# Hybrid decoder layer: order of work in the gates' recurrences and in the mLSTM chunk loop

## The edit

ScalarE computes the exponential and the logarithm of the forget gates ahead of the query and key evictions. On TensorE, the first query and key products, the query and key products of block (1, 0) and the gate projection of chunk 0 stand between the recurrences' small products. ScalarE's eviction of z and o becomes two functions, in the new order. In the chunk loop the scores of the next chunk come behind the query and key products. `order` follows.

```diff
     order += [(n, h) for h in range(4) for n in ("q", "kf")]
-    order += [(n, 4) for n in ("q", "kf")]
-    order += [(n, c) for c in range(2) for n in ("k", "v", "z", "o")]
+    order += [("q", 4), ("kf", 4), ("z", 0), ("k", 0), ("v", 0), ("o", 0), ("k", 1), ("v", 1), ("z", 1), ("o", 1)]
...
             pe.transpose(out=ps[4][:, 128:256], in_=gsp[:, 1, :], identity=ident).then_inc(g_p, 1)
-            for h in range(4):
-                front_block(0, h)
+            front_block(0, 0)
+            front_block(0, 1)
             pe.wait_ge(g_v, 4)
             pe.matmul(ps[4][:, 256:257], lhsT=m1c, rhs=rows[:, 3, 127:128], start=True, stop=True,
                       skip_group_check=True).then_inc(g_p, 1)
+            front_block(0, 2)
+            front_block(0, 3)
             pe.wait_ge(g_v, 8)
             pe.matmul(ps[4][0:1, 384:512], lhsT=rows[:, 4, 127:128], rhs=ident, start=True, stop=True,
                       skip_group_check=True).then_inc(g_p, 1)
+            front_block(1, 0)
+            front_gate(0)
             pe.wait_ge(g_v, 13)
...
             t.then_inc(g_p, 1)
-            front_block(1, 0)
-            for c in range(2):
-                front_kv(c)
-                front_gate(c)
-                front_out(c)
+            front_kv(0)
+            front_out(0)
+            front_kv(1)
+            front_gate(1)
+            front_out(1)
             scores(0)
             for c in range(NT):
                 attend(c)
                 update(c)
+                if c < NT - 5:
+                    front_block((c + 5) // 4, (c + 5) % 4)
                 if c + 1 < NT:
                     scores(c + 1)
-                if c < NT - 5:
-                    front_block((c + 5) // 4, (c + 5) % 4)
...
-            def front_gates(c):
+            def front_gate(c):
                 if c >= 8 and c % 4 == 0:
                     act.wait_ge(l_y, c - 4)
                 evac(("z", c), zsb[(c // 4) % 2][:, c % 4, :], AF.Silu)
+
+            def front_out(c):
                 if c >= 3:
                     act.wait_ge(l_hs, c - 2)
                 evac(("o", c), tgb[c % 3][:].rearrange("p h d -> p (h d)"), AF.Tanh, 0.5)
 
             act.wait_ge(m_xcv, 4 * NB)
-            for h in range(4):
-                front_block(0, h)
 
             act.wait_ge(g_v, 3)
             act.activation(out=LF, in_=GFr, func=AF.Exp, bias=col(0), scale=-1.0).then_inc(g_a, 1)
             act.wait_ge(g_a, 1)
             act.activation(out=LF, in_=LF, func=AF.Ln, bias=1.0).then_inc(g_a, 1)
+            for h in range(4):
+                front_block(0, h)
+            front_block(1, 0)
             act.wait_ge(g_p, 5)
...
-            front_block(1, 0)
-            for c in range(2):
-                front_keys(c)
-                front_gates(c)
+            front_gate(0)
+            front_keys(0)
+            front_out(0)
+            front_keys(1)
+            front_gate(1)
+            front_out(1)
...
                 if c < NT - 2:
-                    front_gates(c + 2)
+                    front_gate(c + 2)
+                    front_out(c + 2)
```

## The computation

```python
x_cv = silu(conv(x_m))                          # 4 heads x 128
q, k = x_cv @ wq_m, x_cv @ wk_m;  v = x_m @ wv_m   # per head
gates = concat(q, k, v) @ w_if + b_if           # i_pre, f_pre: 4 + 4 a token
log_f = log_sigmoid(f_pre);  b = cumsum(log_f in a chunk of 128)
# per chunk, with running stabiliser m, memory C, n:
d = b[t] - b[s] + i[s]  (s <= t);  m_t = max(b[t] + m, max_s d)
s_qk = (q . k) * exp(d - m_t)
h = (s_qk @ v + exp(b + m - m_t) * C q) / max(|den|, exp(-m_t))
C, n, m = decayed and updated by k, v of the chunk
h = sigmoid(o_m) * h;  y_m = (head_layernorm(h) + skip * x_cv) * silu(z_m)
```

## The kernel as it stood

| what | value |
|---|---|
| time, median of 3 runs | 1669.52 us (1668.99 to 1671.1) |
| the profiled execution's own time | 1671.18 us |
| its span, slowest core | 1669.6 us (cores 1660.0 to 1669.6) |
| TensorE matmul busy | 1382.8 us, 83% |
| ScalarE busy | 984.4 us, 59% |
| VectorE busy | 849.1 us, 51% |
| mean granted TensorE clock | 0.956 |

### Its profile

The page is one execution under the profiler, slowest core; times in us unless marked ns, Lnnn a source line. Parts: engine busy times, 40 slices in busy tenths (PEclk is TensorE's granted clock), DMA queues, the critical chain, the costliest instruction groups (busy, mean ns, idle before and its releaser), DMA issues. The chain is left out here.

```text
span 1669.6 us, 34683 instructions; the slowest of 8 cores (1660.0 to 1669.6 us)
## 1 busy us (share of the span) xinstructions
PE 1382.8 (83%) x11364; PEld 777.5 (47%) x11364; DVE 849.1 (51%) x2353; ACT 984.4 (59%) x1592; POOL 184.3 (11%) x259
## 2 busy tenths in 40 slices
PE   1356858888849999989998999989995999729998
PEld 1233324545425555555565556655562444304443
DVE  2445948888844433364324533263313777605554
ACT  4774746666624677766775677756792666502222
POOL 2001003444440000100010000000001000010000
PEclk9998969999969999999999999999997999959999
DMA  9741000000041000200030000000002110075553
GB/s 215 211 139 11 1 1 1 2 2 2 2 38 15 2 2 2 27 2 2 2 27 2 2 2 2 2 2 2 2 2 26 14 14 1 1 151 190 203 205 147
DMA packets 46844, 69.66 MB, mean 42 GB/s; under 512 B 30160, under 2 KB 30288, under 8 KB 46672
## 3 DMA queue, kind: packets, MB, share of 16 engines
q1 hardware_dynamic: 14544, 52.34, 9.5%
q0 software_dynamic: 32128, 15.10, 8.1%
HBM read 65.75 MB, written 16.78 MB: 49 GB/s over the span
## 5 line engine op out<-in xcount | busy, mean ns | idle before, releaser
L989 ACT ACTIVATE pt<-psw 128x1024 bf16<-128x1024 f32 (+1 forms) x576 | 510.4, 964 | 178.7 <-PE psw L927 174.8
L944 PE MATMUL psw<-V,pt 128*128 128x129 bf16 x4224 | 343.7, 222 | 12.4 <-DVE osb L1042 6.2
L944 PEld LDWEIGHTS psw<-V,pt 128*128 128x128 bf16 x4224 | 242.2, 98 | 137.1 <-issue 132.0
L927 PE MATMUL psw<-qd,kd 64*128 64x512 bf16 (+3 forms) x1152 | 215.1, 368 | 6.2 <-ACT pt L989 2.8
L905 PE MATMUL psw<-hT,wd 128*128 128x512 bf16 x768 | 185.0, 386 | 15.2 <-POOL V L880 11.5
L366 PE MATMUL psw<-hT,wm_bf 128*128 128x512 bf16 x512 | 122.8, 385 | 12.4 <-ACT zs L559 9.5
L1160 PE MATMUL psw<-hT,wc 128*128 128x512 bf16 x512 | 123.9, 387 | 9.3 <-DMA wc<-w_in 8.5
L905 PEld LDWEIGHTS psw<-hT,wd 128*128 128x128 bf16 x768 | 71.8, 99 | 90.0 <-issue 22.9
L883 POOL TENSOR_TENSOR dsm<-dsm,dmhalf 128x4 f32<-128x4 f32 x32 | 32.3, 1008 | 734.6 <-DVE dsm L1069 734.6
L927 PEld LDWEIGHTS psw<-qd,kd 64*128 64x128 bf16 x1152 | 59.5, 93 | 98.0 <-issue 51.0
L182 PE MATMUL psw<-ident_bf,xn 128*128 128x128 bf16 x272 | 34.4, 306 | 82.3 <-ACT xn L137 82.3
(11 more groups left out here) (192 smaller groups left out, 2022.6 us busy)
## 6 DMA issues: line engine op xcount, KB each, us to landing
xt<-x SPq DMA_DIRECT2D x32, 512.0 KB, 4.8
hT<-x SPq DMA_DIRECT2D x32, 512.0 KB, 4.1
out<-hT SPq DMA_DIRECT2D x32, 512.0 KB, 2.9
wd<-w_in POOLq DMA_DIRECT2D x16, 256.0 KB, 10.5
wm_bf<-w_in POOLq DMA_DIRECT2D x8, 384.0 KB, 38.5
hT<-w_out POOLq DMA_DIRECT2D x12, 256.0 KB, 20.5
wkv_bf<-w_kv POOLq DMA_DIRECT2D x8, 256.0 KB, 16.2
wc<-w_in POOLq DMA_DIRECT2D x8, 256.0 KB, 8.5
```

Source lines behind the costliest of these rows:

```text
L927: x = pe.matmul(pair(s)[:, m, f:512], lhsT=kdb[h % 2][r, kb * 128:(kb + 1) * 128], rhs=qdb[(8 * h + g) % NQ][r, f:512], start=True, stop=T ...
L944: x = pe.matmul(ps[4 + a // 3][:, (a % 3) * 129:(a % 3 + 1) * 129], lhsT=ptb[s % NP][:, m, t * 128:(t + 1) * 128], rhs=V1b[h % 2][:, kb, : ...
L989: act.activation(out=ptb[s % NP][:, :, f:512], in_=pair(s)[:, :, f:512], func=AF.Exp).then_inc(d_exp, 1)
```

## Forecast, written ahead of the run

Chains between engines, not TensorE alone, were taken to set the pace in both places. Gates 6.9 us less about 2 us, net 5 us, plus loop 3.5 us made 8.5 us: 1661 us, range 1655 to 1665 us.

## Measured

Change in run time: -0.74%.

The changed kernel takes 1656.12 us (median of 4 runs, 1655.45 to 1659.42) against 1669.26 us for the kernel before (4 runs, 1668.07 to 1671.1). The ratio is 0.9926, 95% interval 0.9911 to 0.9941: 13.1 us less. The profiled execution took 1656.29 us. Some executions run in a slower state, with the cores of one die at a lower clock; every time and ratio from here on is of the others.

What follows compares the result with a forecast made beforehand.

Steps and rivals of the forecast that it cites:

- a sum of 8.5 us: Whole kernel: net 5 us from the gates plus 3.5 us from the chunk loop.
- both places: The gates' recurrences and the chunk loop, both chains between engines: net 5 us and 3.5 us.
- The chain of the gates: Gates' recurrences: with the exponential first, the serial chain of small operations starts about 3.9 us earlier.
- About 2 us were set against it: Gates: late gate projection and first output projection's wait behind the 1.28 us table load, against 6.9 us gained.
- The gate projection: Tail behind the gates' chain: the first gate projection leaves it, worth 3.03 us at the low clock.
- the 16 chunks: Chunk loop: query product, ScalarE's evictions and norm 0.22 us earlier; 16 chunks make 3.5 us.
- the 9: Chunk loop: the 9 times the transposes wait for VectorE's mask instead, where nothing is gained.
- the prediction's strongest way to a slower result: Chunk loop: worse phase with GpSimd's products, 17 us more, ending near 1678 us; chance of slower 0.05.
- the mask wait of 0.87 us: Chunk loop: transposes' wait for VectorE's mask, feared in all 29 chunks instead of 9, 17 us more.

## Review

### Why the prediction was right

The gain was predicted as a sum of 8.5 us, and 13.1 us came (1669.26 to 1656.12 us); the direction, both places and the mechanisms held, and two terms were too small; the time fell inside the stated range, near its lower end. The main cause of the result is two independent gains: the gates' stretch is 6.7 us shorter (28.0 to 21.3 us, mean of the cores) and the chunk loop 5.3 us (216.5 to 211.15 us). Run alone, the loop's part gave a ratio of 0.996 and the gates' part 0.9962, together, within their intervals, as much as the change's 0.9926. What is left, about 1 us, lies within the spread of the stages behind (1016.7 to 1026.1 us on single cores) and isn't assigned.

The chain of the gates was to start 3.9 us earlier with the exponential ahead of ScalarE's eight evictions. Right: the first scan, VectorE's first operation on the chain behind the logarithm, came 7.2 us behind the second gate transpose before and 3.3 us after. But this term doesn't stand alone. With only the exponential moved ahead, the gates' stretch fell by 2.3 us in all (ratio 0.9989), because the first small product then stood behind query and key products that waited for the evictions. The placement of the products is what lets the 3.9 us through.

About 2 us were set against it, for a delayed small product and for the table load in front of the output projection. Right: the part from the first scan to the transposes of the chain's rows grew by 0.8 us, and the wait for the table load is 1.05 us, 1.9 us in all.

The gate projection was to take 3.03 us, its time at half clock, out of the tail behind the transposes. This is the term that was mis-sized. The tail fell by 3.6 us net, 4.6 us without the new wait of 1.05 us. 3.0 us of it is the projection, as the prediction had it. Another 0.86 us are the first query and key products of the next block, which left the tail with it and stand in no term of the sum (they started at 238.79 and 239.22 us, the next product at 239.65 us). The remaining 0.7 us is the clock: the products that stayed ran faster, the transposes by 0.2 us and the first key and value products by 0.5 us. On the slowest core of the kernel before, the granted clock was 0.50 from 223 to 239 us and 0.53 to 243.4 us; on that of the changed one it is 1.00 from 231 us on, behind products without a break from 227 us. With the projection alone put back behind the transposes, the clock stayed at 0.50 until 240 us on the slowest core, the projection took 3.62 us instead of 1.89 us, and the gates took 23.65 us instead of 21.3 us on the mean of the cores. The full clock is likely with this order of work, not certain: in two further kernels with the same order in the gates, one with the old order in the loop and one with VectorE's mask moved, one core of eight each fell back to 0.50 between 237 and 240 us, and its gates took 24.4 to 24.5 us. The Trainium skill, "TensorE: Matmul & The Clock Gate", Part 1, says that the array's clock has two levels set by how busy the engine has been; the trace agrees, with granted clocks of 0.50 and 1.00 for the same product. A row's duration at half clock was the right price for taking that product away, but the row could not show that the same product, moved earlier, would speed up those that stayed.

In the chunk loop the query's eviction and ScalarE's norm were to come 0.22 us earlier in the 16 chunks where the norm ended the wait of TensorE's transposes, with nothing in the 9 where VectorE's mask of the next chunk's scores did: 3.5 us. The shift was right, the gain a chunk and the count were not. The value products' wait fell from 0.40 to 0.18 us, but the usual period fell only by 0.15 us, from 7.03 to 6.88 us, since VectorE's mask now ends the transposes' wait in 28 of 29 cases. With VectorE's mask also moved ahead of its state update the usual period became 6.81 us, and with the same move but the old order of the products it stayed at 7.03 us, which is the full 0.22 us. So 25 chunks at 0.15 us make 3.75 us; that this is near the 3.5 us of the sum is luck, a smaller gain in more chunks. The other 1.25 us of the 5.0 us that these 25 chunks gained come from the long chunks, 7.18 to 7.36 us on the profiled core, which have mostly vanished, and 0.4 us of the loop's 5.3 us from its first two chunks.

Those long chunks are the prediction's strongest way to a slower result, with the sign turned. It feared that a shorter chunk would meet GpSimd's products in a worse phase, so that the mask wait of 0.87 us comes in all 29 chunks. The mask did come to end 28 of 29 waits, but at 0.54 us each and in place of the norm's wait, 15.2 us of both against 14.4 us before; and the phase got better. VectorE and GpSimd in a long chunk of the kernel before, from the timelines of the two engines:

```profile
365.12 1.17 DVE L731 SCALAR_TENSOR_TENSOR sm<-sm 128x4 f32<-128x4 f32 x1
366.21 0.68 DVE L722 TENSOR_TENSOR Cn<-Cn,psw 128x516 f32<-128x516 f32 x1
```

```profile
365.11 1.16 POOL L338 TENSOR_TENSOR xmy<-hs,zs 128x512 bf16<-128x512 f32 x1
```

An operation on four columns ends 0.02 us behind GpSimd's product, after 1.17 us; its shortest record in this loop is 0.15 us. In a usual chunk of the changed kernel it comes earlier than that product, and ends 0.02 us behind the one that GpSimd does before:

```profile
340.21 1.04 POOL L315 TENSOR_TENSOR xcv<-xcv,part 128x512 bf16<-128x512 bf16 x1
...
340.90 0.37 DVE L740 SCALAR_TENSOR_TENSOR sm<-sm 128x4 f32<-128x4 f32 x1
...
341.34 1.16 POOL L337 TENSOR_TENSOR xmy<-hs,zs 128x512 bf16<-128x512 f32 x1
```

Before the change this operation took over 1 us in six chunks of the loop up to the last two of the profiled core, about every fourth; after it, it mostly took 0.37 us, with 0.71 us at most there. The Trainium skill, "SBUF — State Buffer", Who interferes with whom, says that a VectorE instruction with two inputs in SBUF contends with a GpSimd instruction that reads SBUF, that the ports they share are locked exclusively, and that the order of issue decides which one waits. The ends in these rows agree with that. The better phase goes with the loop's order and not with the order ahead of it: the operation took over 1 us 4 to 7 times on every core of the three kernels with the old loop order and VectorE's old order (the one before, the gates' part alone, the exponential moved alone), and never on a core of the three with the new loop order (the changed one, the loop's part alone, the projection put back). That it follows from the shorter period was not tested by itself; with the mask ahead of the state update the long chunks came back, every third chunk.

### What to carry to other kernels

When a chain of small operations hands work between engines, moving its head forward pays only if the engines' own program order lets the next small operation pass; place the bulk products between the links so that none of them stands in front of a link while it waits for an eviction. Bulk products placed between the links can also raise the clock for what follows, which a price taken from one row leaves out; here this held on 22 of 24 cores, eight in each of three kernels with this order of work. When one wait in a loop is shortened, look up which wait ended second, since it caps the gain: here 0.15 of 0.22 us in a usual chunk.

### What the runs showed of the hardware

- The granted clock of TensorE went to 1.00 at about 231 us on the slowest core of the changed kernel, behind products without a break from 226.85 us, and stayed there through gaps of 1.05 and 1.10 us. On one core of a kernel with the same order of work in the gates it was 0.84 between 234 and 237 us and 0.50 between 237 and 240 us, and the same stretch took 24.5 us instead of 20.7 to 21.9 us on its other cores.
- Without the gate projection in the series the clock was still 0.50 nine microseconds later on one core, and on another it had been granted 0.89 between 231 and 234 us and was back at 0.54 between 234 and 237 us: 22.45 to 24.1 us for the same stretch of the same program.
- A VectorE operation on 128x4 values took from 0.15 to 1.17 us in the same loop. Where it started with over 0.2 us of one of GpSimd's 128x512 products still to go, it ended within 0.03 us of that product's end, in all 404 such records of the kernel before and the changed one on eight cores; with nothing of GpSimd's in flight it took 0.15 us.
